# Re-ordering the prefix of an mLSTM and gMLP trunk: rows ahead of weights, key transposes by unit, the first norm inside the state sum

### What does this kernel compute?

```python
D_MODEL, BATCH, SEQ = 2048, 4, 4096
def mlstm_layer(xn, w_in, conv_w, conv_b, gate_b, head_g, w_out):
    p = xn @ w_in                                   # [q | k | v | o | z | i | f]
    qk = jax.nn.silu(causal_depthwise_conv(p[..., :o1], conv_w, conv_b))
    ...
    hc = mlstm_cell(q * (MLSTM_QKD ** -0.5), k, v, ig, lf)   # C = decay*C + k^T v, chunk by chunk
    hc = hc * jax.nn.sigmoid(o.astype(f32))
    hc = hc * lax.rsqrt(jnp.mean(hc * hc, axis=-1, keepdims=True) + EPS)
    hc = hc.reshape(bsz, s, MLSTM_INNER) * head_g.astype(f32)
    y = hc.astype(xn.dtype) * jax.nn.silu(z)
    return y @ w_out

def reference(x, ...):
    h = x
    h = h + mlstm_layer(rmsnorm(h, g0), ...)
    h = h + gmlp_layer(rmsnorm(h, g1), ...)
    return rmsnorm(h, gf)
```

### Which lines change?

The prefix asks for the identity, two weight slots and four rows first (two rows in the last two weight slots), then for the rest. Its first key block runs piece by piece as units are normalized; the gates come after it. Keys are transposed one unit at a time, in two PSUM banks emptied in turn by VectorE and ScalarE. Pass one's norm is deferred into the state sum (into spare space until the sum no longer needs the region, then copied). The gates of a pass move into the first head of `phase_a`. In `phase_a` the product of head gain and silu(z) is made on GpSimd, and VectorE makes one product in place of two.

```diff
+        tk.dma("sp", cs[0], identf, ident_d, writes=[identfb])
-        tk.dma("pool", wgs, wg[:], w_in0v[:, :, 16384:16400], writes=[wgb])
-        wq.prime()
+        wq.prime(2)
+        def consts():
+            tk.dma("pool", wgs, wg[:], w_in0v[:, :, 16384:16400], writes=[wgb])
+            wq.prime(NWSLOT - 4)
...
@@ prefix
-            kts = [lk.get("kt%d" % i, [4, 384], BF16) for i in range(2)]
+            kts = [lk.get("kt%d" % i, [4, 384], BF16) for i in range(4)]
-            ns.set_gain(g0bc_d)
+            for t_, b_, _ in wslots[-2:]:
+                ns.rows.append((t_[:, :, :].rearrange("p a b -> p (a b)").bitcast(F32), b_))
+                ns.sems.append(tk.dsem())
...
+                    if i < 2:
+                        n1(i + 4)
+                    elif i < 4:
+                        wq._load()
+                    else:
+                        n1(i + 2)
...
             def norm_unit(i):
-                n1(i + 2)
...
-            n1(0); n1(1); n2(0); n3(0)
+            n1(0)
+            ns.set_gain(g0bc_d)
+            for i in range(1, 4):
+                n1(i)
+            consts()
+            n2(0)
+            n3(0)
...
-            norm_upto(1 + nl)
-            gates(xl, nl)
-            gates_prefix(nl, ne, wpxb[1], True)
...
-                for a in range(0, m, 2):
-                    k = min(2, m - a)
-                    pt, ptb = bankT("PT")
...
+            def ktrans(j, kt, ktb, u, a, wb):
+                kn[0] += 1
+                pt, ptb = bankT(("PT", "PS")[kn[0] % 2])
+                tk.mm([lambda p, b=b: p.transpose(out=pt[:, b, :], in_=kt[:, b, a * 128:(a + 1) * 128],
+                                                  identity=ident[:]) for b in range(4)],
+                      reads=[ktb, identb], writes=[ptb])
+                if kn[0] % 2:
+                    tk.op("dve", lambda v: v.tensor_tensor(
+                        out=kw[:, j, u, :].rearrange("p (h d) -> p h d", h=2),
...
+                else:
+                    for hh in range(2):
+                        tk.op("act", lambda a_, hh=hh: a_.activation(
...
+                        first = half == 0 and j == 0
+                        if first:
+                            norm_upto(1 + u0 + um)
...
-                        sc.defer(2, lambda j=j, kt=kt, ktb=ktb, gu0=gu0, u0=u0, um=um, wb=wb:
-                                 ktrans(j, kt, ktb, gu0, u0, um, wb))
+                        for a in range(um):
+                            f = lambda j=j, kt=kt, ktb=ktb, u=gu0 + u0 + a, a=a, wb=wb: ktrans(j, kt, ktb, u, a, wb)
+                            if first:
+                                held.append(f)
+                            else:
+                                sc.defer(2 + a, f)
                     wq.done(2)
+                    if half == 0 and j == 0:
+                        gates(xl, nl)
+                        gates_prefix(nl, ne, wpxb[1], True)
+                        for k, f in enumerate(held):
+                            sc.defer(3 + k, f)
...
+            def early_norm():
+
+                tns.set_gain(g0bc_d)
...
+                def t2(s):
+                    ss = norm_sq(tns, trow)
+                    norm_scale(tns, trow, ss, s)
+                    t1(s + 1)
+
+                def t3(s):
+                    norm_T(tns, s, S0.xt if m_done[0] else tmp, s)
+
+                t1(0)
+                for s in range(n0):
+                    sc.defer(3 * s + 2, lambda s=s: t2(s))
+                    sc.defer(3 * s + 4, lambda s=s: t3(s))
+
+            def after_m():
+                m_done[0] = True
+                for s in range(n0):
+                    if tmp.b[s].w is not None:
+                        tk.op("dve", lambda v, s=s: v.tensor_copy(out=S0.xt.ap[:, :, 4 + s * 128:132 + s * 128],
+                                                                  in_=tmp.ap[s]),
+                              reads=[tmp.b[s]], writes=[S0.xt.b[s]])
...
+                if j == 2:
+                    early_norm()
+                if j == 3:
+                    after_m()
...
@@ phase_a
+            def y_gain(h, c, sz, szb):
+                hz, hzb = S.hz[c % 2]
+                tk.op("pool", lambda g: g.tensor_tensor(out=hz, in0=S.hg[h % 2][0], in1=sz, op=ALU.mult),
+                      reads=[szb, S.hg[h % 2][1]], writes=[hzb])
...
-                tk.op("dve", lambda v: v.tensor_tensor(out=yb, in0=hc, in1=sz, op=ALU.mult),
-                      reads=[hcb, szb], writes=[ybb])
...
+                    if h == 0 and s == 0:
+                        gates(xt, n)
+                    if h == 0 and s == 3:
+                        gates_main(n)
...
-                            sc.defer(1, lambda h=h, s=s, sz=sz, szb=szb: y_chain(h, s, sz, szb))
-                            sc.defer(3, lambda h=h, s=s: y_trans(h, s))
+                            y_gain(h, s, sz, szb)
+                            sc.defer(1, lambda h=h, s=s: y_chain(h, s))
+                            sc.defer(4, lambda h=h, s=s: y_trans(h, s))
...
@@ phase_e: norm of pass two
-                    sc.defer(4 * s + 3, lambda s=s: a2(s))
-                    sc.defer(4 * s + 4, lambda s=s: a3(s))
-                    sc.defer(4 * s + 6, lambda s=s: norm_T(ns, s, S2.xt, s))
-                sc.defer(4 * n2 + 8, lambda: gates(S2.xt, n2))
-                sc.defer(4 * n2 + 11, lambda: gates_main(n2))
+                    sc.defer(4 * s + 6, lambda s=s: a2(s))
+                    sc.defer(4 * s + 7, lambda s=s: a3(s))
+                    sc.defer(4 * s + 10, lambda s=s: norm_T(ns, s, S2.xt, s))
...
@@ end of build_program
-        ns0 = norm_set(Lay(R2), 2)
-        ns0.set_gain(g0bc_d)
...
-            norm_T(ns0, s, S0.xt, s)
-        gates(S0.xt, n0)
-        gates_main(n0)
+        prefix(main_set(PASSES[0]), PASSES[0])
```

More of the change, by code:

```diff
@@ L192, in _load, with prime @@
         self.nl += 1
-    def prime(self):
-        for _ in self.slots:
+    def prime(self, k):
+        for _ in range(k):
             self._load()
@@ L386, in build_program @@
                 add_cols(("w1", cb), w_out1v, cb * 512, 4)
-        L0 = Lay(R4)
-        wsf, wsfb = L0.get("wsf", [8, 128], F32)
+        L0 = Lay(R2)
         identf, identfb = L0.get("identf", [128], F32)
         cs = [tk.dsem() for _ in range(8)]
[L393 to L397, removed]
+        tk.dma("sp", cs[0], identf, ident_d, writes=[identfb])
         wgs = tk.dsem()
-        tk.dma("pool", wgs, wg[:], w_in0v[:, :, 16384:16400], writes=[wgb])
-        wq.prime()
+        wq.prime(2)
         tk.op("dve", lambda v: v.memset(onesf[:], 1.0), writes=[onesfb])
@@ L404, in build_program @@
         tk.op("dve", lambda v: v.tensor_copy(out=ident[:], in_=identf), reads=[identfb], writes=[identb])
+        def consts():
+            tk.dma("pool", wgs, wg[:], w_in0v[:, :, 16384:16400], writes=[wgb])
+            wq.prime(NWSLOT - 4)
+            for i, (t_, d_, b_) in enumerate((
+                    (flag[:], flag_d, flagb), (convw[:], convw_d.rearrange("p (c j) -> p c j", j=4), convwb),
+                    (convb[:], convb_d, convbb), (gateb[:], gateb_d, gatebb), (lng[:], lng_d, lngb),
+                    (lnb[:], lnb_d, lnbb), (maskT[:], maskT_d, maskTb))):
+                tk.dma("sp", cs[1 + i], t_, d_, writes=[b_])
         class XT:
@@ L419, in cols, with half, __init__ @@
                 return self.ap[:, kc, 4 + u * 128:4 + (u + m) * 128]
+            def half(self, hf, u):
+                return self.ap[:, hf * 8:(hf + 1) * 8, 4 + u * 128:132 + u * 128]
+        class XTmp:
+            def __init__(self, space, n):
+                self.ap = [space.view(u * 4096, [KC, 128], BF16) for u in range(n)]
+                self.b = [space.buf("xt%d" % u, [(u * 4096, (u + 1) * 4096)]) for u in range(n)]
+            def half(self, hf, u):
+                return self.ap[u][:, hf * 8:(hf + 1) * 8, :]
         class NormSet:
@@ L424, in __init__ @@
                 self.sems = [tk.dsem() for _ in rows]
+                self.ring = len(rows)
                 self.i = 0
@@ L435, in norm_set @@
         def norm_set(lay, nrows, junk=None):
+            xnb = [lay.get("xnb%d" % i, [2048], BF16) for i in range(2)]
             gbc = lay.get("gbc", [2048], F32)
             rows = [lay.get("row%d" % i, [2048], F32) for i in range(nrows)]
-            xnb = [lay.get("xnb%d" % i, [2048], BF16) for i in range(2)]
             junk = junk or lay.get("junk", [2048], BF16)
@@ L460, in norm_load @@
             ns.i += 1
-            r, rb = ns.rows[i % len(ns.rows)]
-            tk.dma("sp", ns.sems[i % len(ns.rows)], r, src, reads=list(reads), writes=[rb])
+            k = i if i < len(ns.rows) else i % ns.ring
+            r, rb = ns.rows[k]
+            tk.dma("sp", ns.sems[k], r, src, reads=list(reads), writes=[rb])
             return (r, rb)
@@ L475, in norm_scale @@
             r, rb = row
-            x, xb = ns.xnb[xi % 2]
+            x, xb = ns.xnb[xi % len(ns.xnb)]
```

(97 more changed lines are left out.)

### Where does the old version spend its time?

The page is one execution under the profiler, slowest core; times in us unless marked ns, Lnnn a source line. Parts: engine busy times, 40 slices in busy tenths (PEclk is TensorE's granted clock), DMA queues, the critical chain, the costliest instruction groups (busy, mean ns, idle before and its releaser), DMA issues.

```text
span 5311.6 us, 72302 instructions; the slowest of 8 cores (5284.4 to 5311.6 us)
## 1 busy us (share of the span) xinstructions
PE 4906.5 (92%) x26856; PEld 2452.5 (46%) x26856; DVE 1818.3 (34%) x3378; ACT 1512.0 (28%) x2808; POOL 437.7 (8%) x551
## 2 busy tenths in 40 slices
PE   1787995999999999999999989999999999999998
PEld 1554443444444444444444445554455444444443
DVE  2664003444444431103443134444444220143412
ACT  2422113333333320432221123343434114322201
POOL 0000000111111000000000001111111000000000
PEclk9888996999999999999999999999999999999999
DMA  8344445444444458755556885544444687545567
GB/s 192 87 81 80 58 68 133 74 74 74 74 74 76 72 107 167 134 71 75 80 69 133 180 191 77 74 70 70 70 70 64 129 180 103 78 68 78 79 131 195
DMA packets 433049, 526.13 MB, mean 99 GB/s; under 512 B 15168, under 2 KB 376000, under 8 KB 425664
## 3 DMA queue, kind: packets, MB, share of 16 engines
q0 software_dynamic: 368144, 335.63, 46.0%
q1 hardware_dynamic: 64560, 185.88, 11.1%
HBM read 794.16 MB, written 62.91 MB: 161 GB/s over the span
## 4 chain that ended last, share of the span: by engine, by line
PE 80%; DMA 9%; DVE 4%; issue 3%; ACT 2%; SPq 1%; POOL 0%; DVEq 0%; ACTq 0%; POOLq 0%
PE ps_PJ L588 27%; PE ps_PJ L1187 17%; PE ps_PJ L570 11%; PE ps_PJ L1052 6%; PE ps_PK L1052 4%; PE ps_PK L588 2%; PE ps_PJ L721 2%; PE ps_PN L1052 2%; DMA sb_scr<-h_scr 2%; DMA sb_YT<-xp 2%; DMA sb_w<-w_in 1%; DMA out<-sb_scr 1%; PE ps_PK L721 1%; PE ps_PN L588 1%; PE ps_PN L883 1%
## 5 line engine op out<-in xcount | busy, mean ns | idle before, releaser
L588 PE MATMUL ps_PJ<-sb_w,sb_xnT 128*128 128x512 bf16 x7184 | 1599.1, 379 | 5.2 <-DMA sb_w<-w_in 5.2
L588 PEld LDWEIGHTS ps_PJ<-sb_w,sb_xnT 128*128 128x128 bf16 x7184 | 696.2, 98 | 815.3 <-issue 11.7
L1187 PE MATMUL ps_PJ<-sb_xnT,sb_w 128*128 128x512 bf16 x4096 | 904.9, 379 | 0.0
L570 PE MATMUL ps_PJ<-sb_xnT,sb_w 128*128 128x388 bf16 (+1 forms) x3840 | 598.6, 317 | 14.8 <-DVE sb_scr L1097 7.9
L1187 PEld LDWEIGHTS ps_PJ<-sb_xnT,sb_w 128*128 128x128 bf16 x4096 | 395.5, 98 | 453.5
L580 DVE SCALAR_TENSOR_TENSOR sb_scr<-ps_PJ,sb_convw,sb_scr 128x384 f32<-128x384 f32 (+1 forms) x864 | 488.9, 572 | 219.2 <-ACT sb_scr L575 151.3
L570 PEld LDWEIGHTS ps_PJ<-sb_xnT,sb_w 128*128 128x128 bf16 x3840 | 379.5, 100 | 216.3 <-issue 34.7
L189 POOL DMA_DIRECT2D sb_w<-w_in x288 | 254.0, 891 | 2515.0 <-PE ps_PJ L570 721.8
L1052 PE MATMUL ps_PJ<-sb_w,sb_YT 128*128 128x512 bf16 x1984 | 443.7, 383 | 10.3 <-DMA sb_w<-w_out 10.2
L1052 PE MATMUL ps_PK<-sb_w,sb_YT 128*128 128x512 bf16 x1408 | 312.9, 380 | 5.6 <-DMA sb_w<-w_out 5.6
L1052 PEld LDWEIGHTS ps_PJ<-sb_w,sb_YT 128*128 128x128 bf16 x1984 | 194.8, 99 | 246.3 <-issue 20.1
(11 more groups left out here) (179 smaller groups left out, 4279.8 us busy)
## 6 DMA issues: line engine op xcount, KB each, us to landing
sb_w<-w_in POOLq DMA_DIRECT2D x224, 1024.0 KB, 14.3
sb_w<-w_out POOLq DMA_DIRECT2D x64, 1024.0 KB, 17.1
sb_w<-w_in POOLq DMA_DIRECT2D x64, 512.0 KB, 10.7
h_scr<-sb_scr SPq DMA_DIRECT2D x112, 256.0 KB, 6.5
sb_scr<-h_scr SPq DMA_DIRECT2D x32, 768.0 KB, 8.4
sb_YT<-xp SPq DMA_DIRECT2D x16, 1024.0 KB, 9.0
sb_scr<-xm SPq DMA_DIRECT2D x64, 256.0 KB, 7.2
sb_scr<-h_scr SPq DMA_DIRECT2D x64, 256.0 KB, 6.7
```

The costliest lines, as they stand in the source:

```text
L570: tk.mm([lambda p, kc=kc: p.matmul(pj[:, 0:n + 4], lhsT=wts[kc // 8][0][:, kc % 8, c0:c0 + 128], rhs=xt.ap[:, kc, t0:t0 + n + 4], start=(k ...
L588: tk.mm([lambda p, kc=kc: p.matmul(pj[:, :], lhsT=xt.cols(kc, s), rhs=wts[kc // 8][0][:, kc % 8, :], start=(kc == 0), stop=(kc == KC - 1)) ...
L1187: tk.mm([lambda p, kc=kc: p.matmul(pj[:, 0:m * 128], lhsT=wts[kc // 8][0][:, kc % 8, c0:c0 + 128], rhs=xt.cols(kc, u0, m), start=(kc == 0) ...
```

### How long did it take before?

| | |
|---|---|
| median of 3 runs | 5313.54 us |
| profiled execution, time and span | 5312.72 us, 5311.6 us |
| TensorE (PE) busy | 4906.5 us, 92% |
| VectorE (DVE), ScalarE (ACT) busy | 1818.3 us, 1512.0 us |
| mean granted TensorE clock | 0.975 to 0.978 on the eight cores |
| PE's share of the chain that ended last | 80% (DMA 9%, DVE 4%) |

### Faster or slower?

Run time went down by 2.6%.

The kernel takes 5172.14 us (median of 4 runs, 5169.19 to 5191.55), against 5312.6 us for the kernel before, measured again beside it: a ratio of 0.9744, 95% interval 0.9715 to 0.9774. It is faster by 2.6%, or 140 us; 5125 us were predicted, with a range of 5075 to 5190.

The account below looks back on a forecast made before the run. TensorE was taken to set the time (92% busy), except in two idle stretches and one where it stutters. Gains of 55 + 65 + 60 + 5 = 185 us gave 5125 us, range 5075 to 5190.

Parts of the forecast that it names:

- the key transposes: Key blocks, up to 500 us: one unit in two banks saves 45 us of waits and 20 us of clock.
- The reason given: Key blocks: transposes of one unit in two banks, emptied in turn by two engines, take most of TensorE's waits.
- the start: Before the first key block: asking for two weight slots and four rows first gains 55 us, an estimate.
- The failed step: Start: conv pieces begin at about 65 us, first block through by about 110 us, where before it began near 128 us.
- the rival that the prediction named: DMA stays the limit at the start and VectorE's waits for GpSimd stall the state loop: 5250 us; within 2% given 0.10.
- The norm under the state sum: 800 to 850 us: pass one's norm waits, 58 us, move under the sum; clock gives 10 more; 60 us taken.
- copies and gates: Norm's move under the state sum: copies and gates take back 8 us of its gain.
- The rest: Gate product on GpSimd and shifted norm of pass two touch little that TensorE waits for: 5 us.
- The rival's other half: State loop: extra waits of VectorE for GpSimd stall it; with DMA limiting the start, 5250 us; within 2% given 0.10.
- the largest term: Key blocks, up to 500 us: 65 us, from 45 us of waits and 20 us of clock.

### Why the prediction held, and which terms were off

**The main cause: the key transposes.** They carry 70 to 75 of the 140 us. With them alone put back (two units of 128 rows into one PSUM bank, both emptied by VectorE), the kernel took 5247.3 us against 5172 us, the state sum began 70 us later (476.3 against 406.0 us), TensorE waited 45.0 us for VectorE's weighting again, and the clock of that stretch fell from 0.98 to 0.90. The prediction took 45 us of waits and 20 us of clock from this; the runs show 44 us of idle time and 21 us of longer busy time for the stretch with all units ready, 65 us in all. The reason given was right in part. Transposes of one unit at a time, in two banks, took the waits away: 2.5 us were left. That ScalarE shares the emptying was not needed: with VectorE alone the kernel took 5169.6 to 5177.9 us, and VectorE was busy 165.0 of 202.6 us and held TensorE up for 2.3 us. Whether the second bank or the finer step does it is open. The mean granted clock showed 0.90 where TensorE stopped 14 times for up to 3.8 us in 267 us, and 0.98 where it hardly stopped. The Trainium skill, "TensorE: Matmul & The Clock Gate", Part 1, says that the slow clock is the default and that activity lifts it; the trace agrees, with 0.98 in the dense stretch and 0.53, near the lower of the two levels (1.2 of 2.4 GHz), in the gap before pass one of the kernel before. The first 40 us of the kernel after read otherwise: clock 1.00 with 3.73 us of work, although eight transposes take 1.01 us there and 0.61 us later on. The Trainium skill, "PSUM — Partial Sum Buffer", section "Summary: rules for kernel authors", says that a matmul that runs while PSUM is read should target a different bank; here that goes with waits of 45.0 us in one bank and 2.5 us in two.

**The term that failed: the start.** It was put at 55 us, on the step that the first key block would be through by about 110 us if pieces ran as units arrive. The first piece did come early (57.4 us, against 129.3 us), but the first block was through only near 132 us, and the gates of all units came at 203.6 us, against 187.4 us, with 12 pieces more done. What the start gave can be read where only the transposes were put back: there the state sum began at 476.3 us, against 499.0 us in the kernel before. That is 23 us, not 55.

The order of requests gave 14 of them. With nine units and the gates put ahead of the first block again, and the new order of requests kept, the last gates came at 173.4 us, against 187.4 us in the kernel before, after the same pieces. Running pieces early seems to have given the rest, and only while pieces are slow: the 12 early pieces lengthen the start by 30 us, and save 42 us later at the 3.5 us of a piece with the old transposes, but 31 us at the 2.6 us with the new ones (estimates from these rates). So that kernel, without early pieces, began its sum at 401.6 us against 406.0 us, and took 5177.8 and 5183.2 us, at the same ratio to the kernel before (0.9744) as the kernel after.

The failed step took the two kinds of work to overlap. Once pieces have begun, they take turns: a unit's square, scale and copies stand behind a whole block's evictions in the order of ScalarE and VectorE, and the next block waits for its units. This is read from the traces. Until then the DMA engines are full (share 0.99 and 1.10 in the first two 40 us of the kernel after), which is one half of the rival that the prediction named, DMA as the limit at the start. More rows don't lift that limit: with eight rows asked for ahead in place of four, the kernel took 5176.5 and 5179.4 us, because stores of the normalized units waited up to 34.7 us behind the rows and the first piece came 14 us later, while the stretch behind it got 10 us shorter (means of the eight cores). So the supply of rows plays a part; how much of the term each of the two limits took is open. An overlap with finer steps was not tried.

**The norm under the state sum: right mechanism, wrong size.** 60 us were taken, with 8 us of copies and gates given back. The gap behind the sum did fall from 82.3 to 6.1 us, but the sum grew by 35.6 us: 10.6 us of busy TensorE, mostly the norm's transposes, and the rest waits, one of 22.5 us alone. With the norm behind the sum again, and with both staging buffers for the state's stores, the kernel took 5204.5 and 5208.7 us, so the move, with the one buffer that it left, was worth about 35 us. The lost part has a cause that the prediction left out: space for the norm left one staging buffer in place of two, so that ScalarE must wait for each store before it fills the buffer again. ScalarE, which also copies the norm's transposes, stood 66.7 us on these stores, against 4.9 us in the kernel before. With two buffers and the norm in the sum these waits fell to 18.4 us, TensorE's stop to 11.6 us, and the kernel took 5157.5 to 5162.3 us. So the missing buffer cost 10 to 15 us, and with it in place the move is worth 42 to 51 us. The gates were no cost but a gain: with the norm put back and the gates left in the first head, the gap was 74.2 us against 82.3 us. During the longest stop, ScalarE waited up to 19.7 us for stores of 256 KB while six weight transfers were in flight. The Trainium skill, "DMA: Bandwidth & Descriptors", section "Issuing engines are not separate DMA queues", says that transfers of all issuing engines interleave on the same 16 engines; the trace agrees, since the stores were issued by SyncE and the weights by GpSimd.

**The rest** was put at 5 us and came to 6.5 us on core 1, 8.8 us in the mean of the eight cores. It was not tried by itself. The rival's other half, that VectorE's waits for GpSimd stall the state loop, did not come: VectorE waited 183.3 us for GpSimd's gate product over the kernel, but behind pass one's start TensorE's waits for PSUM banks that ScalarE empties fell from 69.5 to 51.7 us (34.9 + 19.8 + 14.8; 20.0 + 17.2 + 14.5), about as much as a new wait of 18.2 us for VectorE's masked product took back. The shifted norm of pass two touched more than was thought: TensorE's waits for its scaled rows fell from 19.0 to 3.6 us.

**The sum.** Predicted were 55 + 65 + 60 + 5 = 185 us. In the mean of the eight cores, whose spans fell by 146.7 us, the start gave 22 us, the transposes 69, the norm's move 37, the rest of that stage (the gates' move, by the shorter gap) 9, and what lies behind it 9. The start was 33 us too high and the norm 23, and the other terms came out 17 us above theirs, 9 of them from the gates, which the prediction had counted as a cost. So the mechanisms of the largest term and of the norm were right, and that the total still lay in the range, 18 us from its slow end, is in part luck.

### What carries over to other kernels?

Where a short wait recurs on one PSUM bank, count the clock too: 44 us of waits came with 21 us of longer busy time, at a clock of 0.90 in place of 0.98. Splitting the work into one unit per bank and per step of the issue order was enough here, with no second engine. "Runs as soon as its input arrives" only overlaps if the producer's next step isn't issued behind the consumer's work on the same engine; read the order per engine before counting such a gain. What an early start is worth also depends on what the work costs later: 12 early pieces that cost 30 us saved 31 us. When work moves under a busy stage, look at what its buffers displaced and at which engine now stands on a store: a buffer taken from the stores cost 10 to 15 us here.

### What did the runs show that was not expected?

VectorE can be busy for 81% of a stretch (165.0 of 202.6 us) with TensorE full beside it at clock 0.99, so a busy share near that was no limit by itself here. Asking for rows earlier moved the first piece back by 18 us (57.4 to 75.6 us, core 1 of both): the DMA engines were full, and what was asked for first delayed the rest, here a store that the chain needed.
